# The sample's query products with the states as weights and 8 query columns moving

**Profile.** One profiled execution on the slowest core, in us unless ns is written; L12 is line 12 of the kernel. 1 busy time (PEld: TensorE's weight loads), 2 busy tenths in 40 slices (PEclk: granted clock), 3 DMA queues, 4 the chain that ended last, 5 costly groups with the idle time before them and its releaser, 6 DMA issues.

```text
span 715.5 us, 15848 instructions; the slowest of 8 cores (707.9 to 715.5 us)
## 1 busy us (share of the span) xinstructions
PE 674.1 (94%) x4481; PEld 390.5 (55%) x4481; DVE 408.7 (57%) x931; ACT 293.5 (41%) x621; POOL 219.6 (31%) x470
## 2 busy tenths in 40 slices
PE   2687999999999999999999999999999999999995
PEld 2443454444544556766566766566666745555542
DVE  2555263735548456655666665566565546667653
ACT  3533343242333345555445544454555433333221
POOL 2222000000000135544444443454453423443220
PEclk9999999999999999999999999999999999999999
DMA  8974501605111322453356343456423965666652
GB/s 193 292 190 101 99 16 31 104 1 90 30 21 27 74 44 91 122 132 97 89 127 162 80 130 90 105 122 145 118 90 107 184 202 177 206 195 194 187 192 88
DMA packets 50962, 84.82 MB, mean 119 GB/s; under 512 B 4126, under 2 KB 39074, under 8 KB 50866
## 3 DMA queue, kind: packets, MB, share of 16 engines
q1 hardware_dynamic: 45410, 64.41, 29.0%
q0 software_dynamic: 5472, 19.42, 17.0%
HBM read 75.83 MB, written 27.85 MB: 145 GB/s over the span
## 4 chain that ended last, share of the span: by engine, by line
PE 83%; DMA 8%; issue 3%; DVE 3%; ACT 2%; POOL 1%; DVEq 0%; SPq 0%; POOLq 0%; ACTq 0%
PE ps L760 45%; PE ps L1398 15%; PE ps L1105 7%; DMA reg_a<-sC 3%; DMA yT<-xp 2%; PE ps L793 2%; PE ps L1236 2%; PE ps L1227 2%; DMA C_sample<-reg_a 2%; PE ps L1295 2%; PE ps L1290 2%; PE ps L780 1%; PE ps L1109 1%; DVE xnT L603 1%; PE ps L1139 1%
## 5 line engine op out<-in xcount | busy, mean ns | idle before, releaser
L760 PE MATMUL ps<-xnT,wslot 128*128 128x512 bf16 (+2 forms) x1728 | 369.8, 365 | 1.7 <-ACT qT L925 1.0
L760 PEld LDWEIGHTS ps<-xnT,wslot 128*128 128x128 bf16 x1728 | 159.8, 99 | 159.9 <-issue 5.2
L1398 PE MATMUL ps<-wslot,yT 128*128 128x512 bf16 x544 | 121.9, 379 | 1.2 <-DVE xnT L1414 1.1
L1335 POOL TENSOR_TENSOR stt<-stt,mhalf 128x1 f32<-128x1 f32 x68 | 38.9, 572 | 225.7 <-DVE stt L1328 225.7
L1398 PEld LDWEIGHTS ps<-wslot,yT 128*128 128x128 bf16 x544 | 52.4, 98 | 59.6 <-issue 1.6
L1369 DVE SCALAR_TENSOR_TENSOR yT<-ps,mh,yT 128x128 bf16<-128x128 bf16 x136 | 41.3, 345 | 73.8 <-PE ps L1359 73.8
L1105 PE MATMUL ps<-wslot,xnT 128*128 128x256 bf16 (+1 forms) x464 | 60.1, 273 | 0.7 <-ACT kT L907 0.4
L1193 POOL TENSOR_SCALAR reg_g<-reg_a,Wf 128x256 bf16<-128x256 bf16 x64 | 59.3, 927 | 0.0
L1105 PEld LDWEIGHTS ps<-wslot,xnT 128*128 128x128 bf16 (+1 forms) x464 | 44.5, 97 | 17.2 <-issue 1.6
L540 POOL DMA_DIRECT2D wslot<-wi x28 | 16.1, 578 | 122.8 <-PE ps L805 68.6
L1157 DVE SCALAR_TENSOR_TENSOR reg_a<-ps,EX,cst 128x128 bf16<-128x128 f32 x68 | 23.8, 350 | 48.3 <-PE ps L1139 45.7
(11 more groups left out here) (181 smaller groups left out, 863.4 us busy)
## 6 DMA issues: line engine op xcount, KB each, us to landing
reg_a<-sC SPq DMA_DIRECT2D x64, 256.0 KB, 3.7
C_sample<-reg_a SPq DMA_DIRECT2D x64, 256.0 KB, 2.3
wslot<-wi POOLq DMA_DIRECT2D x28, 512.0 KB, 8.1
yT<-xp SPq DMA_DIRECT2D x16, 512.0 KB, 9.1
xnT<-xp SPq DMA_DIRECT2D x16, 512.0 KB, 5.3
y_prompt<-xnT SPq DMA_DIRECT2D x16, 512.0 KB, 5.4
wslot<-wo POOLq DMA_DIRECT2D x8, 512.0 KB, 9.9
C_prompt<-reg_a SPq DMA_DIRECT2D x4, 256.0 KB, 3.8
```

Source lines behind the costliest of these rows:

```text
L760: ins = pe.matmul(out=ps[:, bank, 0:n], lhsT=wt[:, k, f0:f0 + 128], rhs=xnT[:, k, c0:c0 + n], start=(k == 0), stop=(k == 7))
L1335: pool.tensor_tensor(out=s[:, 11:12], in0=s[:, 10:11], in1=mhalf[:, :], op=ALU.pow).then_inc(*tick("pool_pow", i))
L1398: ins = pe.matmul(out=ps[:, bank, :], lhsT=yT[:, ic, c0:c0 + 128], rhs=wt[:, o0:o0 + 512], start=(ic == 0), stop=(ic == 15))
```

**Timings so far.**

- median of 3 runs (717.62 to 718.72): 718.27 us
- profiled execution, span of its slowest core: 715.5 us
- TensorE busy, share of the span: 674.1 us, 94%
- VectorE, ScalarE, GpSimd busy: 408.7, 293.5, 219.6 us
- chain that ended last: TensorE, DMA: 83%, 8%
- 300 to 400 us: TensorE, VectorE, ScalarE, GpSimd busy: 99.39, 62.75, 49.64, 45.90 us
- 300 to 400 us: DMA busy share: 0.47
- granted TensorE clock, slowest core: 0.996

**Computes.**

```python
# per head; the sample has L = 8 tokens per sequence and a state C (256 x 256) of its own per sequence
s = jnp.einsum('bhtd,bhsd->bhts', q, k) * W
num = inter[..., None] * jnp.einsum('bhtd,bhde->bhte', q, C) + jnp.einsum('bhts,bhse->bhte', s, v)
qn = inter * jnp.einsum('bhtd,bhd->bht', q, n) + jnp.sum(s, axis=-1)
h = num / jnp.maximum(jnp.abs(qn), jnp.exp(-m_t))[..., None]
C_new = decay[..., None, None] * C + jnp.einsum('bhs,bhsd,bhse->bhde', w_end, k, v)
# behind it: h is normalised over its 256 columns, and multiplied by the gates
```

**Modification.** The roles in the sample's query product are swapped. The state (128 x 128 blocks of `Csb`) becomes the stationary operand and the 8 query columns move: per sequence four products of 8 columns replace two of 256, and the bank collects the numerators transposed (256 columns of the head in two halves, tokens along the free axis). The product of scores and values is transposed as well. Once per head ScalarE copies the bank to SBUF as fp32 (`numT`), TensorE turns it back with two transposes into the same bank, and the statistics and the normalisation follow one step later than before. The row sum comes from a product of its own with a single column. The band, its copies on GpSimd and its clearing are gone. The meta chunk is computed with 128 rows where it had 16; the weights of the other 112 are zero.

```diff
-CHUNKS = [(CM0, 16)] + [(128 * r, 128) for r in range(16)] + [(CS, 128)]
+CHUNKS = [(CM0, 128)] + [(128 * r, 128) for r in range(16)] + [(CS, 128)]
...
@@ pool_seq
-            if J >= 2:
-                pool.wait_ge(*due("pe_T1", *divmod(J - 2, 16)))
-            pool.tensor_copy(out=band[J % 2][:, :, 120:128], in_=qs[:, :, 8 * j:8 * j + 8]).then_inc(*tick("pool_band", h, j))
+            if J >= 3:
+                pool.wait_ge(*due("pe_T1", *divmod(J - 3, 16)))
             pool.tensor_scalar(out=kwm[J % 3][:, :], in0=ktok[h % 2][:, :], scalar1=Wf[h % 2][:, j:j + 1], scalar2=None,
...
@@ pe_Un
+            pe.wait_ge(*is_free(("S", h, SC)))
+            v_ready(pe, h, SC)
+            pe.matmul(out=ps[:, 7, 64:65], lhsT=s_of(SC)[:, :], rhs=v_of(h, SC)[:, 256:257], start=True, stop=True).then_inc(*tick("pe_Un", h))
...
@@ dve_Un
+            dve.wait_ge(*due("pe_Un", h))
+            dve.wait_ge(*due("dve_qi", h))
+            dve.tensor_tensor(out=den[:, h % 2:h % 2 + 1], in0=ps[:, 7, 64:65], in1=qi[:, h % 2:h % 2 + 1], op=ALU.add
+                              ).then_inc(*tick("dve_den", h))
...
@@ pe_NS
-            pe.matmul(out=ps[:, 6, 0:257], lhsT=s_of(SC)[:, :], rhs=v_of(h, SC)[:, 0:257], start=True, stop=False)
+            for eh in range(2):
+                pe.matmul(out=ps[:, 6, 128 * eh:128 * eh + 128], lhsT=v_of(h, SC)[:, 128 * eh:128 * eh + 128], rhs=s_of(SC)[:, :],
+                          start=(eh == 0), stop=False, skip_group_check=True)
...
@@ pe_T1
-            pe.wait_ge(*due("pool_band", h, j))
+            if j == 0:
+                pe.wait_ge(*due("pool_qs", h))
             pe.wait_ge(*due("act_Csb", h, j))
-            for dc in range(2):
-                pe.matmul(out=ps[:, 6, 0:256], lhsT=band[J % 2][:, dc, 120 - 8 * j:248 - 8 * j], rhs=Csb[J % 2][:, dc, :],
-                          start=False, stop=(j == NSEQ - 1 and dc == 1))
+            for eh in range(2):
+                for dc in range(2):
+                    pe.matmul(out=ps[:, 6, 128 * eh + 8 * j:128 * eh + 8 * j + 8], lhsT=Csb[J % 2][:, dc, 128 * eh:128 * eh + 128],
+                              rhs=qs[:, dc, 8 * j:8 * j + 8], start=False, stop=(j == NSEQ - 1 and eh == 1 and dc == 1),
+                              skip_group_check=True)
...
+        def act_numT(act, h):
+
+            act.wait_ge(*due("pe_T1", h, NSEQ - 1))
+            if h >= 1:
+                act.wait_ge(*due("pe_NT", h - 1))
+            act.activation(out=numT, in_=ps[:, 6, 0:256], func=AF.Copy).then_inc(*freed(("NS", h)))
+
+        def pe_NT(pe, h):
+
+            pe_claim(pe, ("NT", h))
+            for eh in range(2):
+                ins = pe.transpose(out=ps[:, 6, 128 * eh:128 * eh + 128], in_=numT[:, 128 * eh:128 * eh + 128], identity=identf)
+            ins.then_inc(*tick("pe_NT", h))
...
@@ tensor_program, behind pe_Un
+                if s >= 18 and (s - 18) % 17 == 0:
+                    pe_NT(pe, (s - 18) // 17)
...
@@ scalar_program, at the head of the step
+                if s >= 18 and (s - 18) % 17 == 0:
+                    act_numT(act, (s - 18) // 17)
...
@@ gpsimd_program, ahead of the head loop
-            for i in range(2):
-                ins = pool.memset(band[i][:, :, :], 0.0)
-            ins.then_inc(*tick("pool_zero"))
-            pool.wait_ge(*due("pool_zero"))
```

More of the change, by code:

```diff
@@ L317, in bank_table @@
             seq.append((("Un", h), 7))
+        if s >= 18 and (s - 18) % 17 == 0:
+            seq.append((("NT", (s - 18) // 17), 6))
         if s >= 3:
@@ L510, in build_pass @@
         Csb = [cv.get([128, 2, 256], BF16) for _ in range(2)]
-        band = [cv.get([128, 2, 248], BF16) for _ in range(2)]
+        numT = cv.get([128, 256])
+        den = cv.get([128, 2])
         cv = Carve(reg_g, 640)
@@ L1068, in ph_of, with stat_read @@
             return psb(2)[:, 256:512].rearrange("p (d t) -> p d t", t=128)
-        def num_use(h, ct):
-            return ("NS", h) if ct == SC else ("NR", h, ct)
-        def stat_use(i):
+        def stat_read(i):
             h, c = divmod(i, 17)
-            return num_use(h, SC if c == 16 else c + 1)
+            return is_free(("NT", h)) if c == 16 else is_free(("NR", h, c + 1))
         def stat_index(h, ct):
@@ L1179, in pool_qs @@
             if h >= 1:
-                pool.wait_ge(*due("pool_band", h - 1, NSEQ - 1))
+                pool.wait_ge(*due("pe_T1", h - 1, NSEQ - 1))
             pool.tensor_copy(out=qs[:, :, :], in_=qT[:, :, TP:TP + 128]).then_inc(*tick("pool_qs", h))
@@ L1186, in pool_seq @@
             if j == 0:
-                pool.wait_ge(*due("pool_qs", h))
                 pool.wait_ge(*due("dve_W", h))
                 pool.wait_ge(*is_free(("vk", h, SC)))
-            if J >= 2:
-                pool.wait_ge(*due("pe_T1", *divmod(J - 2, 16)))
-            pool.tensor_copy(out=band[J % 2][:, :, 120:128], in_=qs[:, :, 8 * j:8 * j + 8]).then_inc(*tick("pool_band", h, j))
+            if J >= 3:
+                pool.wait_ge(*due("pe_T1", *divmod(J - 3, 16)))
             pool.tensor_scalar(out=kwm[J % 3][:, :], in0=ktok[h % 2][:, :], scalar1=Wf[h % 2][:, j:j + 1], scalar2=None,
@@ L1200, in pe_Un @@
             for dc in range(2):
-                ins = pe.matmul(out=ps[:, 7, 16 * dc:16 * dc + 16], lhsT=ktok[h % 2][:, 128 * dc:128 * dc + 128], rhs=Wm[:, :], start=True, stop=True)
-            ins.then_inc(*tick("pe_Un", h))
+                pe.matmul(out=ps[:, 7, 16 * dc:16 * dc + 16], lhsT=ktok[h % 2][:, 128 * dc:128 * dc + 128], rhs=Wm[:, :], start=True, stop=True)
+            pe.wait_ge(*is_free(("S", h, SC)))
+            v_ready(pe, h, SC)
+            pe.matmul(out=ps[:, 7, 64:65], lhsT=s_of(SC)[:, :], rhs=v_of(h, SC)[:, 256:257], start=True, stop=True).then_inc(*tick("pe_Un", h))
         def dve_Un(dve, h):
@@ L1206, in dve_Un @@
                               op=ALU.mult).then_inc(*tick("dve_ntmp", h))
+            dve.wait_ge(*due("pe_Un", h))
+            dve.wait_ge(*due("dve_qi", h))
+            dve.tensor_tensor(out=den[:, h % 2:h % 2 + 1], in0=ps[:, 7, 64:65], in1=qi[:, h % 2:h % 2 + 1], op=ALU.add
+                              ).then_inc(*tick("dve_den", h))
             dve.wait_ge(*due("dve_ntmp", h))
-            dve.wait_ge(*due("pe_Un", h))
             dve.tensor_tensor(out=nnT[:, :, h:64:4], in0=ps[:, 7, 0:32].rearrange("p (d j) -> p d j", j=16), in1=ntmp[:],
@@ L1308, in dve_stats @@
             s = stt[i % 4]
-            bank = 6 if ct == SC else 3
+            if i >= 4:
+                dve.wait_ge(*stat_read(i - 4))
             if ct == SC:
-                dve.wait_ge(*due("pe_T1", h, NSEQ - 1))
-                dve.wait_ge(*due("dve_qi", h))
+                dve.wait_ge(*due("pe_NT", h))
+                dve.bn_stats(out=s[:, 0:6], in_=ps[:, 6, 0:256]).then_inc(*tick("dve_st", i, 0))
+                dve.wait_ge(*due("dve_den", h))
+                d = den[:, h % 2:h % 2 + 1]
+                dve.scalar_tensor_tensor(out=s[:, 9:10], in0=d, scalar=d, in1=ex(1, ct, h), op0=ALU.mult,
+                                         op1=ALU.max).then_inc(*tick("dve_st", i, 3))
+                dve.wait_ge(*due("dve_st", i, 0))
+                dve.bn_aggr(out=s[:, 6:8], in_=s[:, 0:6]).then_inc(*tick("dve_st", i, 2))
+                dve.wait_ge(*due("dve_st", i, 2))
@@ L1313, in dve_stats @@
             else:
                 dve.wait_ge(*due("pe_NR", h, ct))
[L1315 to L1327, removed]
+                dve.bn_stats(out=s[:, 0:6], in_=ps[:, 3, 0:256]).then_inc(*tick("dve_st", i, 0))
@@ new lines, in dve_stats @@
+                dve.tensor_copy(out=s[:, 8:9], in_=ps[:, 3, 256:257]).then_inc(*tick("dve_st", i, 1))
+                dve.wait_ge(*due("dve_st", i, 0))
+                dve.bn_aggr(out=s[:, 6:8], in_=s[:, 0:6]).then_inc(*tick("dve_st", i, 2))
+                dve.wait_ge(*due("dve_st", i, 1))
+                dve.scalar_tensor_tensor(out=s[:, 9:10], in0=s[:, 8:9], scalar=s[:, 8:9], in1=ex(1, ct, h), op0=ALU.mult,
+                                         op1=ALU.max).then_inc(*tick("dve_st", i, 3))
@@ L1328, in dve_stats @@
+                dve.wait_ge(*due("dve_st", i, 3))
             dve.scalar_tensor_tensor(out=s[:, 10:11], in0=s[:, 9:10], scalar=EPS, in1=s[:, 7:8], op0=ALU.mult,
@@ L1346, in act_h4 @@
                     act.wait_ge(*due("pe_H5", h - 1, SC))
-            elif ct >= 3:
+                act.activation(out=h_of(ct)[:, :], in_=ps[:, 6, 0:256], func=AF.Identity, scale=s[:, 11:12],
+                               bias=s[:, 12:13]).then_inc(*freed(("NT", h)))
+                return
+            if ct >= 3:
                 act.wait_ge(*due("pe_H5", h, ct - 2))
@@ L1350, in act_h4 @@
                 act.wait_ge(*due("pe_H5", h - 1, 14 + ct))
-            use = num_use(h, ct)
-            act.activation(out=h_of(ct)[:, :], in_=ps[:, bank_of[use], 0:256], func=AF.Identity, scale=s[:, 11:12],
-                           bias=s[:, 12:13]).then_inc(*freed(use))
```

(15 more changed lines are left out.)

**Forecast.** TensorE was taken to bound the stage; 4.5 us saved on query products, less 0.9 for turns and 0.2 for the column, plus 0.8 for the meta chunk, gave 4.2 us: 714.1 us, range 711.0 to 719.0.

**After the run.** New time over old: 0.9899, so faster.

The changed kernel takes 711.16 us (median of 4 runs, 710.46 to 712.23) against 718.5 us for the kernel before (717.62 to 719.25), a ratio of 0.9899 with a 95% interval of 0.9884 to 0.9914: 7.3 us faster, where 4.2 had been forecast.

What follows compares the result with a forecast made beforehand.

Steps and rivals of the forecast that it cites:

- I take 0.15: Sample's query products, per sequence and head: four 8-column products cost 0.15 us against 0.22 before, saving 4.5 us over 64.
- The way to the other side that was named: Each 8-column product waits 0.065 us for its weight load, four cost 0.26; kernel at 722.0 us; slower given 0.12.
- The turns: Eight fp32 turns of the numerators on TensorE, about 0.11 us each, cost 0.9 us.
- the new column: The denominator column adds four small products on TensorE, costing 0.2 us.
- The meta chunk with 128 rows: Meta chunk's updates on TensorE get shorter than with 16 rows: about 0.2 us saved per head, 0.8 in all.
- Off the path: The turn through ScalarE delays one normalisation per head by a step, without lengthening the path; no cost counted.
- What TensorE saves there shortens the span: Stage of the change: TensorE busy 99.39 us from 300 to 400 us, chain almost only matmuls, so its savings shorten the span.
- Half load or less: VectorE, ScalarE, GpSimd and the DMA queues are at half load or less over most of the stage of the change.

**Why the prediction was right in its direction and too small.**

The forecast was 714.1 us, 4.2 us faster; measured were 711.2 against 718.5, 7.3 us faster.

**The main cause is the columns that TensorE no longer moves.** TensorE bounds the head loop, and per sequence of the sample two products of 256 columns became four of 8. With nothing but the 8 columns widened back to 128, the changed kernel took 715.7 us against 710.7 (two runs, no interval): 5.0 of the 8.3 us between the changed kernel and the kernel before on the same chip (719.05 us). TensorE's work in the loop, its waits taken off, rose by 6.4 us. With the columns, the 16-row meta chunk and GpSimd's copies undone together it took 718.3 us, a ratio of 0.9992 (0.9977 to 1.0008) to the kernel before: the whole gain was gone.

**The step that failed: "I take 0.15" for the four small products.** The forecast priced them by two pairs of 16-column products in the profile before, of which one gave way to the next group after 0.06 us, the other after 0.13, and took a value between. Measured were 0.08 us for the four in the chain, 0.10 from the first to what follows. That is less than even the quicker pair gave, 0.12 for four. The slower pair was not slow: its successor, a group with weights of 16 columns, started late. The chain of the kernel before gives that pair 0.04 us and the group behind it 0.97, where groups with 128 columns of weights take 0.87. The other term that was missed went the other way: the state update behind the four products takes 0.24 us where it took 0.22, and the forecast had nothing for that. Both together save 0.44 - 0.32 = 0.12 us per sequence, and 64 of them 7.7 us instead of 4.5; by the 6.4 us of work that the widened columns brought back, the term was too small by 1.9 us at least.

That 7.7 - 4.5 = 3.2 us is so near to the 3.1 us between the forecast and the result is partly luck. The forecast had no term for TensorE's waits, which rose by 1.6 to 2.1 us, and none for the distance from the slowest core to the mean of the eight, which shrank by 1.8 us; the two about cancel. The mean of the eight cores fell by 6.7 us.

The Trainium skill's page "TensorE: Matmul & The Clock Gate", section "Back-to-back issue gap", lists an issue floor of about 25 ns for products of up to 64 moving columns. The trace agrees: 0.10 us for four. The same section of the Trainium skill has about 81 ns per product for a sustained stream at 128 columns. The trace with 128 columns moving differs, with 0.22 us for four, 0.055 each, and the measurement decides.

**The way to the other side that was named** was that each small product waits for its weight load, 0.26 us for four, and the kernel ends at 722.0. That did not come. The loads are recorded with 96 ns each, but they overlap: they start some 25 ns apart, as the products do.

**The turns** were put at 0.9 us and the new column at 0.2. The chain has 0.28 us of turns per head, 1.1 in all, and 0.02 for the column, 0.1 in all. With the three parts undone, which leaves the turns, the mean of the eight cores was 714.5 us against 713.3 before; TensorE's work in the loop was only 0.5 us more than before, so the runs do not show the price of the turns by itself.

**The meta chunk with 128 rows** was put at 0.8 us. Undone alone it cost TensorE 0.8 to 0.9 us of work in the loop, and the kernel took 711.7 us against 710.7. The intervals of the two overlap, so the trace shows the size, and the times don't contradict it.

**"Off the path", of the normalisation that comes a step later, was wrong.** In head 3 ScalarE stands behind the factors that GpSimd works out for it, the copies that free TensorE's bank come late, and TensorE waits 1.0 us on every one of the eight cores. No core had this wait before. It is small, but it is a cost that the change made.

**"What TensorE saves there shortens the span" held for most of it.** Work in the loop fell by 7.2 us, the loop by 5.2 to 5.6, as TensorE's waits rose from 2.9 (in the one trace of the kernel before, a quick execution) to 4.5 and 5.0 us: that 1.0 us, and waits for ScalarE, which casts the loaded states in order with its other work. With the loads of the sample's states halved the waits were 3.1 us and the time 708.8, 1.9 us less (ratios to the kernel before 0.9863, from 0.9838 to 0.9888, and 0.9883, from 0.9864 to 0.9902, whose intervals just overlap). ScalarE itself waited 16.1 us for these loads before, 18.5 and 19.5 after, and 15.8 with the loads halved (means of the eight cores).

**"Half load or less" was wrong for VectorE.** It was busy for 62.75 of the 100 us from 300 to 400 us, and for 246.15 of the 400 from 250 to 650. That cost nothing that the traces show: TensorE's waits for anything but ScalarE fell from 1.9 us per core to 0.9.

**Left open:** before the change the slowest core stood 4.1 us above the mean of the eight, after it 2.3, and with the three parts undone still only 2.1. So 1.8 us of what the slowest core gained come from cores that lie closer together, and something in what was not undone (the swapped roles, the turns, the later statistics) does that. Neither the traces nor the runs show which.

**What to carry to other kernels.**

On a path that TensorE sets, let the small dimension move and the large one be the weights: four products of 8 columns with four weight loads cost 0.08 to 0.10 us here, two of 256 columns 0.22, and turning the result costs 0.28 us once per head, against 0.12 saved on each of 16 sequences. When two rows price the same small product differently, look at what follows each of them before taking a value between: the dearer one here held the wait of its successor. And after taking some 2% off an engine's work, ask which engine behind it was just in time: by the traces about a quarter of this gain came back as waits for ScalarE, which itself stood behind loads and behind the later normalisation.

**What the hardware showed that was not expected.**

- Weight loads of 128 x 128 in bf16, recorded with 96 ns, go through at one per 25 ns when only 8 columns move between them.
- Two products whose contraction runs over 16 rows take 0.32 to 0.38 us in the chain, and the pair behind them 0.14 to 0.16, where with 128 rows it is 0.22 and 0.03 to 0.04: the zero rows are cheaper here than their absence.
- An fp32 turn of 128 x 128 holds TensorE for 0.14 us in the chain, a bf16 transpose of the same size for 0.055.
